# Rows of experts 2 to 8 fetched from memory by an indexed transfer, in place of products with the selection matrix

## The chip, the core and the metric

The kernel runs on one core of a Trainium2 chip. A core has a matrix engine (TensorE, PE in the rows; PEld is its loading of weights), a vector engine (VectorE, DVE), a scalar engine (ScalarE, ACT), a general engine (GpSimd, POOL), an engine that only issues transfers (SyncE, SP), and 16 DMA engines that move data between memory (HBM) and the on-chip memory (SBUF). TensorE writes to 8 banks of PSUM, which VectorE and ScalarE read. The metric is the device time of one execution in microseconds; lower is better. Before the change it is 2203.99 us, the median of 3 runs (2200.1 to 2205.16).

## The reference

The model is two blocks of two layers each, in fp32, on one sequence of 256 tokens with 1024 features. The change lies in the last stage, the mixture of experts of the last layer:

```
def swiglu(h, wg, wu, wd):
    return (jax.nn.silu(h @ wg) * (h @ wu)) @ wd

def moe(h, router, wg, wu, wd):
    logits = (h @ router).astype(jnp.float32)
    vals, idx = lax.top_k(logits, TOP_K)            # 2 of 8 experts for each token
    w = jax.nn.softmax(vals, axis=-1)
    gates = jnp.sum(jax.nn.one_hot(idx, N_EXPERTS) * w[..., None], axis=-2)
    y = jnp.zeros_like(h)
    for e in range(N_EXPERTS):
        y = y + gates[..., e:e + 1] * swiglu(h, wg[e], wu[e], wd[e])
    return y
...
    h = rmsnorm(x, ln2_g[l]) * (1.0 + sc2) + sh2
    x = x + g2 * moe(h, ...)
return rmsnorm(x, final_g)
```

Each expert has an inner width of 3072, so its three weight matrices hold 37.7 MB.

## The kernel before

The program goes through the layers one after the other; everything up to the router is left as it is but for names of semaphores. The expert stage runs from about 1307 us to 2193 us of the profiled execution. It takes the experts in order, one **pass** for each: 7 passes in a hardware loop (kind "main", `pe_pass`, `act_pass`, `dve_pass`) and one behind it (kind "last"). A further loop ("extra") serves experts with more than 128 tokens; with these inputs it does not run.

**Weights.** The weights of an expert come as 36 blocks of 128 x 2048 fp32 (1 MB each) in the order gate, gate, up, up, down, down of six chunks c = 0 to 5, where the down blocks of chunk c come behind the up blocks of chunk c + 1. SP loads a block into a ring of 4 (`load`, L2681), once the block four places ahead has been split (semaphore `taken`). ScalarE rounds the block to `weights_hi` (`moe_hi`, L2570), VectorE writes the rest, `weights_lo` = ring - hi (`moe_lo`, L2576). There are 3 slots for the split blocks; a slot comes free when TensorE has used its block (semaphore `used`). TensorE takes 12 products of 512 columns with each block (hi x hi, lo x hi, hi x lo): L2720 for gate and up, L2763 for down.

**A pass** has seven steps i = 0 to 6 (`pe_pass`): gate of chunk i, then four transposes of the product of chunk i - 1 (L2738), then up of chunk i, then down of chunk i - 1. At i = 0 the result of the expert before is scattered back to its tokens (`scatter`), and VectorE adds it up (`add_results`, L2849).

**Gather.** Each expert sees its tokens in 128 slots. `select` on VectorE (L2829, at i = 2 for the next expert) makes `Sel[token, slot]`, 1 where the token has this slot. `gather` on TensorE (L2693) multiplies the normalized rows `xn` with `Sel`: 2 x 8 fp32 products of 128 columns, which give the transposed rows of the expert in banks 0 and 2. In a main pass it stands at i = 6, between the four transposes of chunk 5 and the down blocks of chunk 5. Behind it ScalarE scales the first four feature groups (`act_gathered`, L2785), VectorE the other four (`dve_gathered`, L2836); then ScalarE rounds them to `xg_hi` (L2789) and VectorE forms `xg_lo` (L2840). TensorE's first gate product of the next pass waits for `xg_lo` (semaphore `m_xlo`).

**Order.** There is no scheduler. Each engine runs its own list of instructions in the order in which the code is written, and waits on semaphores. On ScalarE the order behind the transposes of chunk 5 is: round chunk 5 (`hT_hi`, L2808), split the next pass's block 0, scale (L2785), `xg_hi`, split block 1, round the expert's result (L2823), split block 2. On VectorE: `hT_lo` (L2872), split block 0, scale (L2836), `xg_lo`, split block 1, the rest of the result (L2898), split block 2.

Of the kernel before, what the change touches and what calls it, by code (L numbers as in the profile page):

```python
# [8 lines left out]
F32 = mybir.dt.float32  # L9
F32R = mybir.dt.float32r  # L10
I32 = mybir.dt.int32
ALU = mybir.AluOpType
# [26 lines left out]
def const_table():  # L39

    cols, at = [], 0

    def add(name, a):
        nonlocal at
        CONST[name] = (at, a.shape[1])
        cols.append(a.astype(np.float32))
        at += a.shape[1]

    i = np.arange(P)
    row, col = i[:, None], i[None, :]  # L50
# [12 lines left out]
    ang = (np.arange(T, dtype=np.float32)[:, None] * inv[None, :]).astype(np.float32)  # L63
    ang = np.tile(ang.T, (4, 1))
    add("cos", np.cos(ang))
    add("sin", np.sin(ang))
    tri = np.where(col <= row, 0.0, -BIG)

    add("causal", np.concatenate([tri, np.zeros((P, P)), tri], 1))
    add("before", (row < col) * 1.0)  # L70
    add("iota", np.tile(col, (P, 1)))
    strict, incl = (row < col) * 1.0, (row <= col) * 1.0
    add("pairmask", np.concatenate([strict, incl, strict, incl], 1))
    add("headones", (row // DH == col // DH) * 1.0)
    add("headsel", np.stack([i < DH, i >= DH], 1) * 1.0)
    add("lnx_eps", np.full((P, 1), LNX_EPS))
    add("iota8", np.tile(np.arange(8)[None], (P, 2)))
    return np.ascontiguousarray(np.concatenate(cols, 1))
# [135 lines left out]
def build(nc, a, out):  # L214
# [6 lines left out]
    with ExitStack() as ctx:  # L221
# [535 lines left out]
        with ExitStack() as stage:  # L757
            x_in = sem("x_in")
# [4 lines left out]
            with engine_programs() as block:  # L763
                @block.sync
                def _(sp):
                    sp.dma_start(cst[:, 0:EARLY], a["consts"][:, 0:EARLY]).then_inc(early_in, 16)
                    sp.dma_start(resid[:], a["x"][0].rearrange("(t p) d -> p t d", p=P)).then_inc(x_in, 16)
                    feed(sp, 3)
                    sp.dma_start(cst[:, EARLY:ROPE], a["consts"][:, EARLY:ROPE]).then_inc(cst_in, 16)
                    feed(sp, 5)  # L770
                    sp.dma_start(cst[:, ROPE:], a["consts"][:, ROPE:]).then_inc(cst_rest, 16)
                    feed(sp)
# [10 lines left out]
                def _(act):  # L783
# [3 lines left out]
                    act.wait_ge(x_in, 16)  # L787
# [849 lines left out]
        inv_clear = sem("inv_clear")  # L1637
# [15 lines left out]
        with ExitStack() as stage:  # L1653
# [59 lines left out]
            with engine_programs() as block:  # L1713
# [10 lines left out]
                def _(pool):  # L1724
                    pool.wait_ge(bonus_done, 1)
                    pool.memset(Z.rearrange("p a b -> p (a b)"), 0.0).then_inc(inv_clear, 1)
                    pool.wait_ge(inv_clear, 1)
                    pool.memset(AT[:].rearrange("p a b -> p (a b)")[:, 1024:2048:33], 1.0).then_inc(inv_clear, 1)
                    pool.memset(XT[:], 0.0).then_inc(inv_clear, 1)
# [254 lines left out]
                def _(dve):  # L1984
# [15 lines left out]
                    dve.wait_ge(inv_clear, 3)  # L2000
# [140 lines left out]
        pads_clear = sem("pads_clear")  # L2141
# [16 lines left out]
        def mixer(l, no, then, norm):  # L2158
# [5 lines left out]
            with ExitStack() as stage:  # L2164
# [22 lines left out]
                with engine_programs() as block:  # L2187
# [5 lines left out]
                    def _(pool):  # L2193
                        pool.wait_ge(summed, begun)
                        for b in bd:
                            ins = pool.memset(b[:], 0.0)
                            ins.then_inc(pads_clear, 1)
                        pool.memset(xp[:, :, 0:3], 0.0).then_inc(pads_clear, 1)
                        pool.wait_ge(pads_clear, 3 * l + 3)
# [201 lines left out]
                    def _(dve):  # L2401
# [16 lines left out]
                        def conv(i):  # L2418
                            if i == 0:
                                dve.wait_ge(pads_clear, 3 * l + 3)  # L2420
# [128 lines left out]
        m_xhi, m_xlo, m_hlo, m_oh, m_gc, m_st = (sem("m_" + n) for n in ("xhi", "xlo", "hlo", "oh", "gc", "st"))  # L2549
# [6 lines left out]
        yacc = sb("yacc", [P, TT, D])  # L2556
        E = EXPERTS
        with ExitStack() as stage:
# [20 lines left out]
            with engine_programs() as block:  # L2579
                @block.sync  # L2580
                def _(sp):
                    sp.wait_ge(summed, sums[0])
                    sp.dma_start(router[:], a["moe_router_2"][0].rearrange("(k p) n -> p k n", p=P)).then_inc(late_in, 16)

# [71 lines left out]
        with ExitStack() as stage:  # L2656
            xg = sb("xg", [P, KT, P], stage=stage)
            Sel = sb("Sel", [P, TT, P], stage=stage)
# [37 lines left out]

            def scatter(pe, s, t):
# [11 lines left out]
            def pe_pass(pe, e, n, second, span, kind):  # L2709
# [15 lines left out]
                for i in range(CH + 1):  # L2725
                    if i < CH:
                        if i >= 2:
                            pe.wait_ge(m_sg, n * CH + (i - 1))
                        up("gate", i, pb[i % 2])
# [14 lines left out]
                    if i == 0:  # L2744
# [4 lines left out]
                        ins.then_inc(m_gt, 1)  # L2749
                    if i == CH and kind == "main":  # L2750
                        gather(pe, n + 1)
# [105 lines left out]
            def dve_pass(dve, e, n, second, span, kind):  # L2857
# [5 lines left out]
                for i in range(CH + 1):  # L2863
# [10 lines left out]
                    if i < CH:  # L2874
# [5 lines left out]
                        nc.vector.tensor_tensor(hh[:, i % 2, :], sg[:, i % 2, :], pb[2 + i % 2][:], ALU.mult).then_inc(m_h, 1)  # L2880
                    if i == 0 and kind != "extra":
# [37 lines left out]
            with engine_programs() as block:  # L2919
# [15 lines left out]
                def _(pool):  # L2935
# [3 lines left out]
                    pool.memset(ST[:].bitcast(F32), 0.0).then_inc(m_st, 1)  # L2939
# [8 lines left out]
                def _(pe):  # L2948
                    gather(pe, 0)
                    pe.wait_ge(m_st, 1)  # L2950
# [69 lines left out]
```

## Time and profile before

| | |
|---|---|
| median of 3 runs | 2203.99 us (2200.1 to 2205.16) |
| the profiled execution | 2206.66 us, of which the span of the program is 2204.8 us |
| mean granted TensorE clock | 0.956 of full speed |
| TensorE busy | 2038.1 us (92%) |
| VectorE busy | 1732.8 us (79%) |
| ScalarE busy | 1252.4 us (57%) |
| GpSimd busy | 49.2 us (2%) |
| DMA | 534.07 MB, mean 242 GB/s over the span |

The first number of a row of the timeline is the start in microseconds from the start of the span, the second its length; what stands in brackets is how long the engine was idle before it, and what ended this. Products on TensorE overlap, so the length of one says less than the distance from its start to the next start. A share of busy time is a mean over stages with different limits; for this change only the expert stage counts, and in it the seven places where one pass meets the next.

### The profile page before, as it was taken

To read this page: it belongs to the slowest core of one execution; us is meant where nothing else is said; L and a number is where in the kernel's file an instruction comes from. 1 tells how busy PE (TensorE), PEld (TensorE's weight loads), DVE (VectorE), ACT (ScalarE), POOL (GpSimd) and SP (SyncE) were. 2 spreads that over 40 slices of the span, in tenths; PEclk is the share of its full clock that TensorE was granted. 3 is DMA by queue.
4 is the path that set the end of the run, shared out by engine and by line. 5 is a ranking of instruction groups with operands and counts; after the bars stand their busy time and mean duration, and the time that the engine had idled before them with its cause. 6 is when DMAs were issued, how large, how long until landed. Compare 5 with 4: busy or idle time off the path is not lost. (4 is left out here: it accounts for less than half of the span.)

```text
span 2204.8 us, 31528 instructions
## 1 busy us (share of the span) xinstructions
PE 2038.1 (92%) x12420; PEld 1778.7 (81%) x12421; DVE 1732.8 (79%) x1979; ACT 1252.4 (57%) x1262; POOL 49.2 (2%) x87
## 2 busy tenths in 40 slices
PE   6989996996789999889999869999999999999996
PEld 6879995986679988779998758888878888888885
DVE  6748886787568877677787758898889898989886
ACT  5654444441244445654345737777777777777774
POOL 0000000000000000000000000000000000000000
PEclk9999998996699998999999979999999999999998
DMA  6337862201367654268873328898999998989894
GB/s 242 134 144 276 298 247 79 96 2 40 116 227 262 254 191 139 96 238 306 306 286 139 115 77 310 342 361 341 345 340 355 338 364 338 367 331 371 331 368 177
DMA packets 79068, 534.07 MB, mean 242 GB/s; under 512 B 11648, under 2 KB 13056, under 8 KB 15216
## 3 DMA queue, kind: packets, MB, share of 16 engines
q1 hardware_dynamic: 71440, 481.04, 58.4%
q0 software_dynamic: 7376, 51.25, 6.2%
q8 instruction: 77, 1.26, 0.2%
q10 hardware_dynamic: 144, 0.26, 0.0%
q14 instruction: 31, 0.25, 0.0%
HBM read 531.47 MB, written 1.05 MB: 242 GB/s over the span
## 5 line engine op out<-in xcount | busy, mean ns | idle before, releaser
L2576 DVE TENSOR_TENSOR weights_lo<-ring,weights_hi 128x2048 fp32r<-128x2048 f32 x288 | 656.5, 2291 | 97.6 <-ACT weights_hi L2570 95.6
L2570 ACT CAST weights_hi<-ring 128x2048 fp32r<-128x2048 f32 x288 | 550.7, 1916 | 158.3 <-PE bank L2720 69.6
L659 PE MATMUL bank<-acts_hi,weights_hi 128*128 128x256 f32 x1600 | 463.6, 290 | 30.1 <-DVE weights_lo L373 11.9
L373 DVE TENSOR_TENSOR weights_lo<-ring,weights_hi 128x2048 fp32r<-128x2048 f32 x162 | 370.1, 2290 | 142.7 <-ACT weights_hi L365 141.2
L659 PE MATMUL bank<-acts_hi,weights_lo 128*128 128x256 f32 x1600 | 457.0, 286 | 0.0
L659 PE MATMUL bank<-acts_lo,weights_hi 128*128 128x256 f32 x1600 | 456.0, 285 | 0.0
L365 ACT CAST weights_hi<-ring 128x2048 fp32r<-128x2048 f32 x162 | 308.2, 1907 | 236.4 <-PE bank L659 208.2
L659 PEld LDWEIGHTS bank<-acts_hi,weights_hi 128*128 128x128 f32 x1600 | 307.9, 192 | 38.1 <-issue 17.2
L2720 PE MATMUL bank<-weights_hi,xg_hi 128*128 128x512 f32 x768 | 307.8, 401 | 6.2 <-DVE xg_lo L2840 4.2
L659 PEld LDWEIGHTS bank<-acts_lo,weights_hi 128*128 128x128 f32 x1600 | 308.0, 192 | 2.7 <-issue 1.4
L659 PEld LDWEIGHTS bank<-acts_hi,weights_lo 128*128 128x128 f32 x1600 | 307.0, 192 | 0.0
L2720 PE MATMUL bank<-weights_hi,xg_lo 128*128 128x512 f32 x768 | 302.5, 394 | 0.0
L2720 PE MATMUL bank<-weights_lo,xg_hi 128*128 128x512 f32 x768 | 300.8, 392 | 0.0
L2720 PEld LDWEIGHTS bank<-weights_hi,xg_hi 128*128 128x128 f32 x768 | 145.0, 189 | 39.0 <-issue 4.8
L2720 PEld LDWEIGHTS bank<-weights_hi,xg_lo 128*128 128x128 f32 x768 | 144.8, 189 | 32.9
L2720 PEld LDWEIGHTS bank<-weights_lo,xg_hi 128*128 128x128 f32 x768 | 145.0, 189 | 30.1
L2763 PE MATMUL bank<-weights_hi,hT_hi 128*128 128x512 f32 x384 | 119.9, 393 | 2.0 <-DVE hT_lo L2872 2.0
L2763 PE MATMUL bank<-weights_lo,hT_hi 128*128 128x512 f32 x384 | 119.4, 392 | 0.0
L2763 PE MATMUL bank<-weights_hi,hT_lo 128*128 128x512 f32 x384 | 119.0, 391 | 0.0
L1303 DVE CUSTOM_DVE_ANT_0 ada<-ada,silu_c 128x1024 f32<-128x1024 f32 x96 | 113.5, 1219 | 0.0
L690 PE MATMUL bank<-weights_hi,hid_hi_part 128*128 128x512 f32 x272 | 89.5, 403 | 1.6 <-DVE hid_lo_part L1291 1.6
L690 PE MATMUL bank<-weights_lo,hid_hi_part 128*128 128x512 f32 x272 | 87.3, 395 | 0.0
(436 smaller groups left out, 2657.7 us busy)
## 6 DMA issues: line engine op xcount, KB each, us to landing
ring<-in_experts SPq DMA_DIRECT2D x288, 1024.0 KB, 5.3
ring<-in_dense SPq DMA_DIRECT2D x162, 1024.0 KB, 4.9
ada<-in_ada POOLq DMA_DIRECT2D x48, 1024.0 KB, 5.1
silu_c<-in_c SPq DMA_DIRECT2D x3, 512.0 KB, 5.7
resid<-in_x SPq DMA_DIRECT2D x1, 1024.0 KB, 6.8
out<-resid SPq DMA_DIRECT2D x2, 512.0 KB, 2.6
cst<-in_consts SPq DMA_DIRECT2D x1, 649.5 KB, 8.6
kh<-in_rwkv_g SPq DMA_DIRECT2D x1, 512.0 KB, 7.7
```

Of the source, the lines that this page charges most:

```text
L365: nc.scalar.copy(split[0][:, n % SPLITS, :], ring[:, n % RING, :]).then_inc(hi_ready, 1)
L373: nc.vector.tensor_tensor(split[1][:, n % SPLITS, :], ring[:, n % RING, :], split[0][:, n % SPLITS, :].bitcast(F32), ALU.subtract).then_in ...
L659: ins = nc.tensor.matmul(bank[:, f * T:(f + 1) * T], split[w][:, m % SPLITS, k * 256 + f * P:k * 256 + (f + 1) * P], acts[x][:, k, :], sta ...
L690: ins = nc.tensor.matmul(pb[4 + 2 * t + h][:], src[x][:, tile + f, t * P:(t + 1) * P], split[w][:, m % SPLITS, f * D + h * 512:f * D + (h ...
L1303: ins = nc.vector.tensor_tensor_reduce(out=w, in0=w, in1=silu_c[:], op0=ALU.mult, op1=ALU.add, scale=1.0, scalar=0.0, accum_out=mods[:, l, ...
L2570: nc.scalar.copy(split[0][:, (moe_first + j) % SPLITS, :], ring[:, slot, :]).then_inc(hi_ready, 1)
L2576: nc.vector.tensor_tensor(split[1][:, at, :], ring[:, (moe_first + j) % RING, :], split[0][:, at, :].bitcast(F32), ALU.subtract).then_inc( ...
L2720: ins = nc.tensor.matmul(bank[:], xp[x][:, 4 * half + k, :], split[w][:, slot, k * 512:(k + 1) * 512], start=(half == 0 and k == 0 and w + ...
L2763: ins = nc.tensor.matmul(pb[6 + b][:], hT[x][:, c % 2, q * P:(q + 1) * P], split[w][:, slot, f * D + b * 512:f * D + (b + 1) * 512], start ...
```

## The change

The normalized rows `xn` are also written to a tensor in memory, `kept_rows`, by two transfers of 512 KB on SP's queue, before the routing. The gather of expert 1 stays as it is. For experts 2 to 8:

- at i = 3 of the pass before, behind the up blocks of chunk 3, `find_rows` forms on TensorE the 128 row numbers: two fp32 products of `Sel` with a column of token numbers (a new constant of two columns), one column wide, in bank 0. VectorE copies them to `rows_at` as integers;
- GpSimd waits for this copy (`row_read`) and issues one indexed transfer of 128 rows of 4 KB from `kept_rows` to the SBUF tile `rows`;
- at i = 6, where the gather stood, `turn_rows` waits for the transfer (`rows_in`) and transposes the eight feature groups of `rows` into banks 0 and 2, with the same two increments of `m_gath`;
- gate of chunk 4, which writes bank 0, also waits for `row_read`.

Some semaphores are put together under one name (`rows_moved`, `cleared`).

```
+    add("token", np.stack([i, i + P], 1))
...
+                    sp.wait_ge(normed, normed_made[0])
+                    for t in range(TT):
+                        sp.dma_start(kept_rows[t * P:(t + 1) * P, :], xn[:, t, :]).then_inc(rows_moved, 16)
...
+            def find_rows(pe, n):
+
+                pe.wait_ge(m_sel, n + 1)
+                pe.wait_ge(m_sg, n * CH - (CH - 3))
+                for t in range(TT):
+                    ins = nc.tensor.matmul(pb[0][:, 0:1], Sel[:, t, :], const("token", t, 1), start=(t == 0), stop=(t == 1))
+                ins.then_inc(row_found, 1)
+
+            def turn_rows(pe, n):
+
+                pe.wait_ge(rows_in, n * 16)
+                for b in range(2):
+                    for k in range(4):
+                        f = 4 * b + k
+                        ins = nc.tensor.transpose(pb[2 * b][:, k * P:(k + 1) * P], rows[:, f * P:(f + 1) * P], ident)
+                    ins.then_inc(m_gath, 1)
...
+                        if i == 4 and kind == "main":
+                            pe.wait_ge(row_read, n + 1)
                         up("gate", i, pb[i % 2])
...
+                    if i == 3 and kind == "main":
+                        find_rows(pe, n + 1)
                     if i == CH and kind == "main":
-                        gather(pe, n + 1)
+                        turn_rows(pe, n + 1)
...
+                    if i == 3 and kind == "main":
+                        dve.wait_ge(row_found, n + 1)
+                        nc.vector.tensor_copy(rows_at[:], pb[0][:, 0:1]).then_inc(row_read, 1)
...
-                    pool.memset(ST[:].bitcast(F32), 0.0).then_inc(m_st, 1)
+                    pool.memset(ST[:].bitcast(F32), 0.0).then_inc(cleared, 1)
+                    pool.wait_ge(rows_moved, 48)
+                    for e in range(E - 1):
+                        pool.wait_ge(row_read, e + 1)
+                        pool.indirect_dma_start(rows[:], None, kept_rows, bass.IndirectOffsetOnAxis(ap=rows_at[:].bitcast(U32), axis=0)).then_inc(rows_in, 16)
```

TensorE at i = 6 of a main pass, before: the transposes of chunk 5, the gather (16 products), the first down products.

```order
L2738 MATMUL bank<-cst,mhh 128x128 [waits m_h]
L2738 MATMUL bank<-cst,mhh 128x128 x3
L2688 REGISTER_ALU
L2693 MATMUL bank<-Sel,xn 128x128 [waits m_sel]
L2693 MATMUL bank<-Sel,xn 128x128 x15
L2674 REGISTER_ALU [waits m_hlo]
L2763 MATMUL bank<-weights_hi,hT_hi 128x512 [waits taken]
```

The same place in the changed kernel, whose lines have other numbers (L2766 is L2738 of before, L2793 is L2763).

```order
L2766 MATMUL bank<-cst,mhh 128x128 [waits m_h]
L2766 MATMUL bank<-cst,mhh 128x128 x3
L2716 REGISTER_ALU
L2720 MATMUL bank<-cst,rows 128x128 [waits rows_in]
L2720 MATMUL bank<-cst,rows 128x128 x7
L2683 REGISTER_ALU [waits m_hlo]
L2793 MATMUL bank<-weights_hi,hT_hi 128x512 [waits taken]
```

Sixteen products have become eight transposes; what stands ahead and behind is the same.

TensorE at i = 3 of a main pass, before: the last up product of chunk 3, and the first down products of chunk 2.

```order
L2720 MATMUL bank<-weights_hi,xg_hi 128x512
L2720 MATMUL bank<-weights_lo,xg_hi 128x512
L2720 MATMUL bank<-weights_hi,xg_lo 128x512
L2674 REGISTER_ALU [waits m_hlo]
L2763 MATMUL bank<-weights_hi,hT_hi 128x512 [waits taken]
```

The same place in the changed kernel (L2746 is L2720 of before).

```order
L2746 MATMUL bank<-weights_hi,xg_hi 128x512
L2746 MATMUL bank<-weights_lo,xg_hi 128x512
L2746 MATMUL bank<-weights_hi,xg_lo 128x512
L2708 REGISTER_ALU
L2709 ISA [waits m_sel]
L2711 MATMUL bank<-cst,Sel 128x1 [waits m_sg]
L2711 MATMUL bank<-cst,Sel 128x1
L2683 REGISTER_ALU [waits m_hlo]
L2793 MATMUL bank<-weights_hi,hT_hi 128x512 [waits taken]
```

The two products of one column stand between the up and the down blocks. GpSimd's list in the expert stage of the changed kernel; before, it ends with the memset of `ST`.

```order
L2971 MEMSET moe_hi 128x1024
L2971 MEMSET moe_lo 128x1024
L2972 MEMSET ST 128x256
L2976 DMA rows<-kept_rows,rows_at 128x1024 [waits row_read,rows_moved]
L2976 DMA rows<-kept_rows,rows_at 128x1024 [waits row_read] x6
```

Seven transfers are new on GpSimd's queue, and nothing stands behind them there.

## Rows read from the trace of the kernel before

**Rows 1.** Busy time by pass: start:end, length, engines with counts, clock, DMA share, GB/s
```profile
1428.00:1536.00 108.00, 108.00 (x502) 89.19 (x502) 95.63 (x63) 81.35 (x59) 0.00 (x0) 1.00 0.91 352
```

**Rows 2.** Timeline of TensorE where pass 1 meets pass 2
```profile
1419.23 0.60 PE L2738 MATMUL bank<-cst,mhh 128*128 128x128 f32 x4
1419.66 3.74 PE L2693 MATMUL bank<-Sel,xn 128*128 128x128 f32 x32
1423.15 0.70 PE L2763 MATMUL bank<-weights_hi,hT_hi 128*128 128x512 f32 x2
...
1428.75 0.39 PE L2720 MATMUL bank<-weights_hi,xg_hi 128*128 128x512 f32 x1
```

**Rows 3.** Timeline of ScalarE at the same place
```profile
1419.86 0.58 ACT L2808 CAST hT_hi<-bank 128x512 fp32r<-128x512 f32 x1 [1.28 <-PE bank L2738]
1420.34 1.90 ACT L2570 CAST weights_hi<-ring 128x2048 fp32r<-128x2048 f32 x1
...
1425.89 1.05 ACT L2789 CAST xg_hi<-xg 128x1024 fp32r<-128x1024 f32 x1 [2.23 <-DVE xg L2836]
...
1429.02 1.08 ACT L2823 CAST moe_hi<-bank 128x512 fp32r<-128x512 f32 x2 [0.27 <-PE bank L2763]
```

**Rows 4.** Timeline of VectorE at the same place
```profile
1422.28 2.29 DVE L2576 TENSOR_TENSOR weights_lo<-ring,weights_hi 128x2048 fp32r<-128x2048 f32 x1 [0.77 <-ACT weights_hi L2570]
...
1426.97 1.23 DVE L2840 TENSOR_TENSOR xg_lo<-xg,xg_hi 128x1024 fp32r<-128x1024 f32 x1 [1.11 <-ACT xg_hi L2789]
```

**Rows 5.** Timeline where pass 7 meets pass 8: VectorE, then TensorE
```profile
2077.25 1.23 DVE L2840 TENSOR_TENSOR xg_lo<-xg,xg_hi 128x1024 fp32r<-128x1024 f32 x1 [1.12 <-ACT xg_hi L2789]
2078.53 0.50 PE L2720 MATMUL bank<-weights_hi,xg_hi 128*128 128x512 f32 x1
```

**Rows 6.** Timeline at the seventh block of pass 2: VectorE, then TensorE
```profile
1445.51 4.49 DVE L2576 TENSOR_TENSOR weights_lo<-ring,weights_hi 128x2048 fp32r<-128x2048 f32 x2
...
1447.86 0.50 PE L2720 MATMUL bank<-weights_hi,xg_hi 128*128 128x512 f32 x1
```

**Rows 7.** ScalarE's waits for DMA in passes 3, 4, 5, 7: total, times, longest
```profile
ACT weights_hi L2570 <- DMA ring<-in_experts: 14.4, 15, 2.8
ACT weights_hi L2570 <- DMA ring<-in_experts: 16.3, 16, 2.7
ACT weights_hi L2570 <- DMA ring<-in_experts: 4.4, 4, 2.4
ACT weights_hi L2570 <- DMA ring<-in_experts: 10.0, 9, 2.5
```

**Rows 8.** DMA from 1675 to 1740 us, in pass 4
```profile
DMA packets 3256, 23.76 MB, mean 366 GB/s; under 512 B 356, under 2 KB 356, under 8 KB 356
```

**Rows 9.** Timeline of TensorE in the routing: small fp32 products
```profile
1303.56 0.57 PE L2603 MATMUL bank<-w,cst 128*128 128x8 f32 x2
1303.99 0.57 PE L2604 MATMUL bank<-w,cst 128*128 128x8 f32 x2
```

**Rows 10.** Busy time by stretch, columns as in rows 1
```profile
1272.00:1274.00 2.00, 0.07 (x1) 0.00 (x0) 1.86 (x3) 1.06 (x2) 0.00 (x0) 1.00 0.00 0
1274.00:1276.00 2.00, 1.71 (x7) 1.42 (x8) 0.89 (x2) 2.00 (x3) 0.00 (x0) 1.00 0.00 0
...
1302.00:1304.00 2.00, 0.89 (x5) 0.89 (x5) 1.58 (x11) 0.20 (x1) 0.00 (x0) 0.50 0.00 0
```

**Rows 11.** Timeline of VectorE: a small copy; one row-scaling at two places
```profile
1299.90 0.17 DVE L2622 COPY lg<-bank 128x16 f32<-128x16 f32 x1 [5.21 <-PE bank L2596]
...
949.14 0.75 DVE L497 TENSOR_SCALAR xn<-resid,stat 128x1024 f32<-128x1024 f32 x1
...
1287.31 2.36 DVE L497 TENSOR_SCALAR xn<-resid,stat 128x1024 f32<-128x1024 f32 x1
```

**Rows 12.** Timeline of GpSimd: the memset before the routing
```profile
1287.33 1.80 POOL L2588 MEMSET yacc<- 128x2048 f32 x1 [114.61 <-DVE resid L715]
```

**Rows 13.** The page's DMA issues: size of one, median us from issue to landing
```profile
ada<-in_ada POOLq DMA_DIRECT2D x48, 1024.0 KB, 5.1
```

More of the change, by code:

```diff
@@ L11 @@
 I32 = mybir.dt.int32
+U32 = mybir.dt.uint32
 ALU = mybir.AluOpType
@@ L757, in build @@
         with ExitStack() as stage:
-            x_in = sem("x_in")
+            rows_moved = sem("rows_moved")
             early_in = sem("early_in")
@@ L766, in _ @@
                     sp.dma_start(cst[:, 0:EARLY], a["consts"][:, 0:EARLY]).then_inc(early_in, 16)
-                    sp.dma_start(resid[:], a["x"][0].rearrange("(t p) d -> p t d", p=P)).then_inc(x_in, 16)
+                    sp.dma_start(resid[:], a["x"][0].rearrange("(t p) d -> p t d", p=P)).then_inc(rows_moved, 16)
                     feed(sp, 3)
@@ L786, in _ @@
                     nc.scalar.activation(stat[:, 8:9], const("rms_eps"), ACT.Sqrt)
-                    act.wait_ge(x_in, 16)
+                    act.wait_ge(rows_moved, 16)
                     norm.act_rows(act)
@@ L1636, in build @@
         ad_done, ad_read, be_done, be_read, be_masked = (sem(n) for n in ("ad_done", "ad_read", "be_done", "be_read", "be_masked"))
-        inv_clear = sem("inv_clear")
+        cleared = sem("cleared")
         bonus_out = sem("bonus_out")
@@ L1725, in _ @@
                     pool.wait_ge(bonus_done, 1)
[L1726 to L1729, printed above, removed]
+                    pool.memset(Z.rearrange("p a b -> p (a b)"), 0.0).then_inc(cleared, 1)
+                    pool.wait_ge(cleared, 1)
+                    pool.memset(AT[:].rearrange("p a b -> p (a b)")[:, 1024:2048:33], 1.0).then_inc(cleared, 1)
+                    pool.memset(XT[:], 0.0).then_inc(cleared, 1)
                 @block.tensor
@@ L1999, in _ @@
                     dve_step.wait(dve)
-                    dve.wait_ge(inv_clear, 3)
+                    dve.wait_ge(cleared, 3)
                     for j in range(31):
@@ L2140, in build @@
         lru_in = sem("lru_in")
-        pads_clear = sem("pads_clear")
         win_read = sem("win_read")
@@ L2196, in _ @@
                             ins = pool.memset(b[:], 0.0)
-                            ins.then_inc(pads_clear, 1)
-                        pool.memset(xp[:, :, 0:3], 0.0).then_inc(pads_clear, 1)
-                        pool.wait_ge(pads_clear, 3 * l + 3)
+                            ins.then_inc(cleared, 1)
+                        pool.memset(xp[:, :, 0:3], 0.0).then_inc(cleared, 1)
+                        pool.wait_ge(cleared, 3 * l + 6)
                         for b, name in zip(bd, ("gate_a_w_2", "gate_x_w_2")):
@@ L2419, in conv @@
                             if i == 0:
-                                dve.wait_ge(pads_clear, 3 * l + 3)
+                                dve.wait_ge(cleared, 3 * l + 6)
                                 dve.wait_ge(win_read, 10 * l + X1 + 1)
@@ L2548, in build @@
         m_t, m_ht, m_oe, m_sc, m_y = (sem("m_" + n) for n in ("t", "ht", "oe", "sc", "y"))
-        m_xhi, m_xlo, m_hlo, m_oh, m_gc, m_st = (sem("m_" + n) for n in ("xhi", "xlo", "hlo", "oh", "gc", "st"))
+        m_xhi, m_xlo, m_hlo, m_oh, m_gc = (sem("m_" + n) for n in ("xhi", "xlo", "hlo", "oh", "gc"))
         routed = sem("routed")
@@ L2556, in build @@
         yacc = sb("yacc", [P, TT, D])
+        rows_at = sb("rows_at", [P, 1], I32)
+        kept_rows = nc.dram_tensor("kept_rows", (T, D), F32).ap()
+        row_found, rows_in = sem("row_found"), sem("rows_in")
+        row_read = sem("row_read")
         E = EXPERTS
@@ L2657, in build @@
             xg = sb("xg", [P, KT, P], stage=stage)
+            rows = sb("rows", [P, D], stage=stage)
             Sel = sb("Sel", [P, TT, P], stage=stage)
@@ L2949, in _ @@
                     gather(pe, 0)
-                    pe.wait_ge(m_st, 1)
+                    pe.wait_ge(cleared, 10)
                     all_passes(pe, pe_pass)
```

## Prediction, made before the changed kernel was run

> **What bounds the kernel now.** I read the busy time by pass first, then the timeline of the three busy engines where one pass meets the next, then ScalarE's waits pass by pass. In a pass without disturbance TensorE is busy all of its 108 us, with the DMA engines at 0.91 [rows 1]: TensorE is the bound, the transfers follow closely. Between two passes TensorE runs, one behind the other, the four transposes of chunk 5, the gather, the last 24 down products, and then the first gate product of the next expert [rows 2]. Beside this runs a chain that starts at the same transposes and needs no result of the gather at its start: ScalarE rounds chunk 5 at 1419.86 us (it had waited for the transposes) and splits the next expert's first block from 1420.34; VectorE finishes that split from 1422.28, scales its half, ScalarE rounds `xg_hi` from 1425.89 (it waited 2.23 us for VectorE), and VectorE forms `xg_lo` from 1426.97 to 1428.20 [rows 3, 4]. The first gate product, which needs `xg_lo`, starts at 1428.75 [rows 2]. So the two paths are almost equally long: the gather ends long before either engine wants its banks.
>
> **What goes at TensorE.** From the gather to the first down product are 1423.15 - 1419.66 = 3.49 us; four transposes take 1419.66 - 1419.23 = 0.43 us [rows 2], so the eight new ones 0.86 us. That takes 2.63 us off TensorE's path at each of seven places, 18.4 us in all. But the other chain hangs on order, not on the gather: on both engines a block's split stands ahead of the scaling, and its times stay. At the last of the seven places TensorE started 0.05 us behind the end of `xg_lo` (2077.25 + 1.23 = 2078.48, then 2078.53 [rows 5]); it can come no earlier there. At the first place it came 0.55 us behind, so it can come 0.50 us earlier, at 1428.25. By the same two rows the seven places, from the first to the last, give 0.50, 0.49, 0.08, 0.36, 0.50, 0.51 and 0: 2.4 us in all. The other 16 us turn into waits: TensorE is through with the down products at 1419.66 + 0.86 + 5.60 = 1426.12 and waits 2.1 us for `xg_lo`.
>
> Of the 2.4 us a part is lost again within the pass. At its seventh block VectorE ends its split at 1445.51 + 2.29 = 1447.80, and TensorE starts at 1447.86 [rows 6]: there VectorE sets the pace. Its run begins with splits by ScalarE that come behind the rounding of the result at 1429.02, and that had waited only 0.27 us for TensorE [rows 3]. So about 0.27 us are kept at the four places like the first, about 0.1 at the fourth, none at the third and the last: **-1.2 us** (bounds 0 and -2.4).
>
> **What is added on TensorE.** `find_rows` is two fp32 products of one column. The trace has no such product; the nearest are fp32 products of 8 columns in the routing, 1303.99 - 1303.56 = 0.43 us apart [rows 9], at a granted clock of 0.50 [rows 10]. The place at i = 3 has clock 1.00 [rows 1], so 0.22 us each. The gather bears this out: its 16 products, also at full clock, take 3.49 / 16 = 0.22 us each. Two are 0.43 us a pass; bounds are 0 (where TensorE would have waited for weights anyway) and 0.86 us (as in the routing). They stand in the stretch in which TensorE is the bound, so nothing hides them: 0.43 us in each of the passes 1, 2 and 6, **+1.3 us**; in the other four they fall into the wait of the next part.
>
> **What is added on the DMA engines.** Each of the seven transfers moves 128 rows of 4 KB, 0.524 MB, in the middle of the stream of weights. From the copy of the row numbers to its use are 14 blocks at 5.60 / 2 = 2.80 us [rows 2], 39 us, and a transfer of twice the size on GpSimd's queue landed in 5.1 us [rows 13], so TensorE does not wait for the transfer itself. What it does is to push weights back. In passes 3, 4 and 7 ScalarE waits 14.4, 16.3 and 10.0 us for blocks to land, and 4.4 us in pass 5 [rows 7]; in pass 4 the engines moved 366 GB/s for 65 us on end [rows 8], less than the 375 GB/s (1.049 MB in 2.80 us [rows 2]) that TensorE would use. There 0.524 MB cost 0.524 / 366e-6 = 1.43 us each. I take 1.43 us in passes 3 and 4, and 1.0 in passes 5 and 7, which run short of weights for a part of the time: **+4.9 us**. In passes 2 and 6 the same view has no wait for DMA at all, and in pass 1 a short one at its start; blocks lie ready there, and the delay is taken up. Bounds: 0 (a pause between two passes makes up for all) and 7 x 1.43 = 10.0 us.
>
> By the Trainium skill (DMA: Bandwidth & Descriptors, section "Issuing engines are not separate DMA queues") transfers from all engines run on the same 16 DMA engines and interleave. By that the new queue brings no bandwidth of its own, and the term stays; with a path of its own it would be 0, and the sum +0.1 us. No row here shows the two queues at once in this stage.
>
> **What costs nothing.** VectorE's copy is 0.17 us [rows 11], behind work that ends later than `find_rows`; VectorE has 108 - 95.6 = 12.4 us idle in a pass [rows 1]. Without that cover it is 7 x 0.17 = 1.2 us. Gate of chunk 4 waits for this copy only behind the two down blocks (5.6 us). The two writes of `xn` go out before the routing, when the DMA engines stand still (share 0.00 at 1302 us [rows 10]); behind them on SP's queue is the load of the expert's fifth block, which waits for a split on VectorE behind the routing; if that cover were gone, 1 MB at 366 GB/s is 2.9 us, once. Nothing stands behind the transfers on GpSimd's queue.
>
> **Sum.** -1.2 + 1.3 + 4.9 = +5.0 us. The profiled execution took 2206.66 us (2204.8 of span and 1.9 around it), so the same execution with the change is 2211.7 us. The median shown is 2203.99, 2.7 us lower, and I carry the difference over to it: **2209 us**. What a measurement of this kernel can tell from no change is about 0.2%, 4.4 us: faster is below 2199.6, slower above 2208.4.
>
> **Rivals.**
> - *The transfers are hidden* (chance 0.24). For it: in passes 1, 2 and 6 there are no waits for DMA, and between passes the ring fills again. Against it: rows 7. Then -1.2 + 7 x 0.43 = +1.8 us, 2206 us on the median.
> - *VectorE is held by GpSimd* (0.14). The same row-scaling takes 0.75 us at 949 us and 2.36 us at 1287 us [rows 11], where a GpSimd memset of 1.80 us ran from 1287.33 [rows 12]: an instruction of GpSimd can hold one of VectorE. If forming and issuing the indexed transfer does that to a split, VectorE loses up to 1.6 us at i = 3 or 4. Half of it is taken up by VectorE's idle time there, so 0.8 us a pass reach TensorE: 2209 + 7 x 0.8 = 2215 us. The rule for it in the Trainium skill (SBUF — State Buffer, section "Who interferes with whom") is that a VectorE instruction with two inputs from SBUF, as the split is, blocks against a GpSimd instruction that reads SBUF; whether an indexed transfer counts as one, no row here shows.
> - *TensorE's clock falls in the new wait* (0.04). A wait of 2.1 us at each place might bring it to 1.2 GHz, as the longer idle time ahead of the routing did (0.50 [rows 10]). Against it: at 1272 us TensorE did 0.07 us of work in 2 us and the clock stayed at 1.00 in this stretch and the next [rows 10]. If each wait cost 3 us of half speed, 1.5 us each, the time is 2209 + 10 = 2219 us.
> - *The gather was the bound* (0.06). If ScalarE and VectorE get ahead in the new wait and the chain shortens with it, the 2.63 us count in full: 7 x (0.43 - 2.63) = -15.4 us, with the transfers -10.5: 2193 us. Against it: the chain's splits stand ahead of the scaling in both lists, and the first of them starts right behind the transposes [rows 3, 4]; it decides only if that order did not hold.
> - My forecast, 2204 to 2215 us, has the remaining 0.52.
>
> That the change does not do what it says I leave out: the list of TensorE shows transposes in place of products.
>
> **Chances and range.** Slower by over 0.2%: a good half of the forecast (0.31), all of the held VectorE and the clock (0.18), and a little of the hidden transfers (0.03), 0.52. Faster: the fourth rival and the spread of the runs (2200.1 to 2205.2), 0.08. Within: 0.40. The range goes from 2200 to 2219 us: it leaves out the fourth rival and what lies beyond a held VectorE.
>
> **What would show it.** Right: at the seven places TensorE waits some 2 us for `xg_lo` (L2840 of before); the transposes come close behind those of chunk 5; the chain from the rounding of chunk 5 to `xg_lo` keeps its 8.3 us; two products at i = 3 of 0.2 us each; in passes 3, 4 and 7 longer waits of ScalarE for DMA behind the transfer. Wrong: `xg_lo` ends earlier relative to the transposes of chunk 5 than the 8.3 us; splits on VectorE longer than 2.29 us beside GpSimd; a wait of TensorE for `rows_in`; a granted clock below 1.00 in the passes.

## The result: 10 us slower, and the profile after

The changed kernel takes 2214.61 us (median of 8 runs, 2211.64 to 2216.62), the kernel before 2204.57 beside it (8 runs): ratio 1.0042, 95% interval 1.0028 to 1.0056. The profiled execution took 2213.8 us with a span of 2212.0. The forecast was 2209 (2200 to 2219), slower the likeliest.

A pass without disturbance, one in which no engine waits for weights to land, grew from 107.44 us (pass 2 of before) to 109.04 (passes 2 to 7 of after lie between 108.99 and 109.08); these are distances between first gate products. The busy times of one pass, columns as in [rows 1]:

```profile
1430.00:1538.00 108.00, 107.09 (x478) 86.09 (x478) 95.00 (x63) 79.56 (x59) 2.79 (x1) 1.00 0.90 350
```

Against [rows 1] TensorE has lost its gather, GpSimd has 2.79 us of one indexed transfer, and TensorE idles by 0.9 us. The clock stays at 1.00. TensorE where pass 1 meets pass 2, which answers to [rows 2]:

```profile
1420.77 0.60 PE L2766 MATMUL bank<-cst,mhh 128*128 128x128 f32 x4
1421.20 1.04 PE L2720 MATMUL bank<-cst,rows 128*128 128x128 f32 x8
1423.14 0.73 PE L2793 MATMUL bank<-weights_hi,hT_hi 128*128 128x512 f32 x2 [0.90 <-DVE hT_lo L2902]
...
1429.86 0.49 PE L2746 MATMUL bank<-weights_hi,xg_hi 128*128 128x512 f32 x1 [0.86 <-DVE xg_lo L2870]
```

ScalarE and VectorE there ([rows 3, 4]):

```profile
1421.40 0.59 ACT L2838 CAST hT_hi<-bank 128x512 fp32r<-128x512 f32 x1 [1.32 <-PE bank L2766]
...
1427.42 1.05 ACT L2819 CAST xg_hi<-xg 128x1024 fp32r<-128x1024 f32 x1 [2.23 <-DVE xg L2866]
```
```profile
1422.32 0.68 DVE L2902 TENSOR_TENSOR hT_lo<-bank,hT_hi 128x512 fp32r<-128x512 f32 x1
1423.82 2.29 DVE L2581 TENSOR_TENSOR weights_lo<-ring,weights_hi 128x2048 fp32r<-128x2048 f32 x1 [0.82 <-ACT weights_hi L2575]
...
1428.51 1.23 DVE L2870 TENSOR_TENSOR xg_lo<-xg,xg_hi 128x1024 fp32r<-128x1024 f32 x1 [1.11 <-ACT xg_hi L2819]
```

From the start of `hT_hi` to the end of `xg_lo` are 1429.74 - 1421.40 = 8.34 us, as before (1419.86 to 1428.20 [rows 3, 4]). There are two new waits, not one: TensorE waits for `hT_lo`, which the gather had covered, and for `xg_lo`. TensorE's waits from the end of pass 1 on, first of before and then of after (total us, times, longest):

```profile
PE bank L2763 <- DVE hT_lo L2872: 2.0, 2, 1.8
PE bank L2720 <- DVE weights_lo L2576: 1.9, 3, 0.8
PE bank L2720 <- DVE xg_lo L2840: 0.3, 1, 0.3
```
```profile
PE bank L2793 <- DVE hT_lo L2902: 8.1, 8, 1.8
PE bank L2746 <- DVE xg_lo L2870: 6.1, 7, 0.9
```

Without the 1.8 us in the last pass, which before has too, these are 12.4 us, against the 18.4 us that were to come off TensorE's path; they can't be the loss. It lies in the products that the change doesn't touch. First and last of 24 gate products that run without a wait, before and after:

```profile
2051.09 0.39 PE L2720 MATMUL bank<-weights_hi,xg_hi 128*128 128x512 f32 x1
...
2056.36 0.40 PE L2720 MATMUL bank<-weights_hi,xg_lo 128*128 128x512 f32 x1
```
```profile
2040.60 0.39 PE L2746 MATMUL bank<-weights_hi,xg_hi 128*128 128x512 f32 x1
...
2045.96 0.39 PE L2746 MATMUL bank<-weights_hi,xg_lo 128*128 128x512 f32 x1
```

5.27 / 23 = 229 ns from start to start before, 5.36 / 23 = 233 ns after. Over all gate and up products of the stage (2142 and 2141 distances) the median is 229 and 234 ns, the same in all eight passes, the last one too, which has neither new instructions nor a transfer. The dense stages before it keep their 232 ns. The mean grows from 229.4 to 233.2 ns; on the 432 products of a pass that is 1.6 us.

In the allocations of the two programs the tile of row numbers takes 32 bytes and the tile of fetched rows 4096, ahead of the other tiles of the stage. So `xg_hi`, `xg_lo`, `hT_hi` and `hT_lo`, each loaded into TensorE as the operand past which the weights stream, begin 4128 bytes later. I count a place as the remainder of its start, in bytes of a partition, divided by 256 ("modulo 256"): 64 before, 96 after. The weights (`weights_hi`, `weights_lo`) stay at 128.

### The profile page after: what moved, and what is told of

The parts are those of the page before. It is cut to its first block and busy times, and to the rows that moved or that the text cites. A ratio compares the mean times of both kernels' runs of the same rounds, so it can differ in the third digit from the quotient of the medians.

```text
span 2212.0 us, 31286 instructions
## 1 busy us (share of the span) xinstructions
PE 2033.3 (92%) x12280; PEld 1759.7 (80%) x12281; DVE 1734.0 (78%) x1986; ACT 1251.2 (57%) x1262; POOL 68.1 (3%) x94
## 5 line engine op out<-in xcount | busy, mean ns | idle before, releaser
L2746 PE MATMUL bank<-weights_hi,xg_hi 128*128 128x512 f32 x768 | 309.4, 403 | 10.2 <-DVE xg_lo L2870 10.2
L2746 PE MATMUL bank<-weights_lo,xg_hi 128*128 128x512 f32 x768 | 304.1, 396 | 0.0
L2746 PE MATMUL bank<-weights_hi,xg_lo 128*128 128x512 f32 x768 | 304.0, 396 | 0.0
L2746 PEld LDWEIGHTS bank<-weights_hi,xg_hi 128*128 128x128 f32 x768 | 144.7, 188 | 47.3 <-issue 12.1
L2746 PEld LDWEIGHTS bank<-weights_hi,xg_lo 128*128 128x128 f32 x768 | 144.6, 188 | 35.3
L2746 PEld LDWEIGHTS bank<-weights_lo,xg_hi 128*128 128x128 f32 x768 | 144.8, 189 | 32.2
L2793 PE MATMUL bank<-weights_hi,hT_hi 128*128 128x512 f32 x384 | 122.1, 399 | 8.1 <-DVE hT_lo L2902 8.1
L2793 PE MATMUL bank<-weights_lo,hT_hi 128*128 128x512 f32 x384 | 120.7, 395 | 0.0
L2793 PE MATMUL bank<-weights_hi,hT_lo 128*128 128x512 f32 x384 | 120.7, 395 | 0.0
L2793 PEld LDWEIGHTS bank<-weights_hi,hT_hi 128*128 128x128 f32 x384 | 70.7, 188 | 26.5 <-DVE weights_lo L2581 8.3
```

The costliest lines, as they stand in the source:

```text
L2746: ins = nc.tensor.matmul(bank[:], xp[x][:, 4 * half + k, :], split[w][:, slot, k * 512:(k + 1) * 512], start=(half == 0 and k == 0 and w + ...
L2793: ins = nc.tensor.matmul(pb[6 + b][:], hT[x][:, c % 2, q * P:(q + 1) * P], split[w][:, slot, f * D + b * 512:f * D + (b + 1) * 512], start ...
```

## The experiments

All ratios are to runs of the kernel before on the same chip; "pass" is the shortest of passes 2 to 7 of the profiled execution, "ns" the median distance of gate and up products. The chips differ: the kernel before took 2207.82 us beside e1 to e4, 2209.23 beside e5 to e8, 2210.38 beside e9 and e10, and 2211.83 beside e11 and e12, so times are compared through the ratios. These differ by up to 0.1% from the quotients of the medians. e7, e11 and e12 have the 64 bytes of e2.

| Run | xg_hi mod 256 | ns | pass, us | time, us | ratio (95%) |
|---|---|---|---|---|---|
| before | 64 | 229 | 107.44 | 2204.57 | 1 |
| after | 96 | 234 | 108.99 | 2214.61 | 1.0042 (1.0028 to 1.0056) |
| e1 before, +32 bytes | 96 | 234 | 109.04 | 2216.20 | 1.0046 (1.0029 to 1.0064) |
| e2 after, 64 bytes | 128 | 227 | 106.93 | 2203.73 | 0.9987 (0.9974 to 1.0001) |
| e3 e2 without transfers | 128 | 227 | 106.97 | 2207.10 | 1.0005 (0.9991 to 1.0020) |
| e4 before, half the gather | 64 | 229 | 106.98 | 2205.12 | 0.9992 (0.9978 to 1.0007) |
| e5 before, +64 bytes | 128 | 227 | 106.86 | 2203.79 | 0.9975 (0.9963 to 0.9988) |
| e6 after, 128 bytes | 192 | 233 | 109.04 | 2217.28 | 1.0031 (1.0021 to 1.0042) |
| e7 rows turned earlier | 128 | 227 | 105.89 | 2200.86 | 0.9952 (0.9936 to 0.9968) |
| e8 after, 192 bytes | 0 | 232 | 108.70 | 2218.06 | 1.0031 (1.0018 to 1.0044) |
| e9 before, weights +32 too | 96 (weights 160) | 229 | 107.47 | 2208.83 | 0.9983 (0.9970 to 0.9996) |
| e10 before, two gaps | 96, hT_hi 128 | 234, down 227 | 108.48 | 2210.62 | 1.0003 (0.9987 to 1.0018) |
| e11 hidden units ahead | 128 | 227 | 104.65 | 2195.23 | 0.9931 (0.9908 to 0.9955) |
| e12 e11 without transfers | 128 | 227 | 105.74 | 2195.99 | 0.9933 (0.9915 to 0.9951) |

**e1: the address alone.**

```
 yacc = sb("yacc", [P, TT, D])
+spare = sb("spare", [P, 8])
```

> The kernel before, with an unused 32-byte tile put ahead of the expert stage's tiles. No instruction is added or moved; the gathered rows and the down projection's activations (xg_hi, xg_lo, hT_hi, hT_lo) begin 32 bytes later, at an odd multiple of 32 as in the changed kernel. Theory A (the address of the loaded operand sets the pace of the 512-column products): their start-to-start spacing goes from 229 ns to about 234 ns in all eight passes, 36 blocks of 12 at +0.05 us each is +1.7 us per pass, +14 us at most, less what passes that wait for transfers hide: about 2215 (2212 to 2219). Rival B (the new instructions of the pass, or where the code lies, slow the products): nothing changes, 229 ns and 2204 us.

A tile of 32 bytes that nothing uses makes the kernel before as slow as the changed one. Its pace, first and last of 24 gate products: (2047.06 - 2041.69) / 23 = 233 ns.

```profile
2041.69 0.39 PE L2721 MATMUL bank<-weights_hi,xg_hi 128*128 128x512 f32 x1
...
2047.06 0.39 PE L2721 MATMUL bank<-weights_hi,xg_lo 128*128 128x512 f32 x1
```

Rival B falls. Since e1 and after run at one pace, their difference, block by block, is the change itself. In pass 7: +0.43 us at the two blocks behind `find_rows` (0.35 and 0.08), -1.55 at the block in which transposes stand for the gather, +0.96 at the last block (the wait for `xg_lo`), +0.11 at the first; all others within 0.01. Sum -0.05 us; passes 3 to 6 give -0.03, +0.04, -0.02 and +0.01.

**e2, e3: the change at a better address, with and without the transfers.**

```
-rows_at = sb("rows_at", [P, 1], I32)
+rows_at = sb("rows_at", [P, 16], I32)[:, 0:1]
...  (e3 besides)
-    pool.indirect_dma_start(rows[:], None, kept_rows, ...).then_inc(rows_in, 16)
+pool.memset(rows[:], 0.0).then_inc(rows_in, 1)
```

> The changed kernel with the tile of row numbers 64 bytes wide in place of 4 (which take 32), so that xg_hi, xg_lo, hT_hi and hT_lo begin at multiples of 64 again, and with no other edit. Theory A: spacing 229 ns again, passes of about 107.3 us where no transfer is late, and with the transfers at their limit about 2204 (2199 to 2209), the time without the address effect. Rival B: 234 ns and 2214 us as the changed kernel.

> As the changed kernel with 64 bytes for the row numbers, and without the seven indexed transfers: the tile of fetched rows is cleared once at the stage's start and its eight transposes wait for that alone, so the rows of experts 2 to 8 are left out of the result. Products that find the row numbers, their copy, the transposes and the first store of the rows to memory all stay. Theory C (the transfers take time from the weights' transfers, the term of 4.9 us of the forecast): 4 to 6 us below the kernel with the transfers. Rival D (hidden: the weights that wait are the transfers' own limit, and 3.5 MB beside 300 MB in the stage shows little): within 2 us of it.

e2 takes back all of the loss, and the pace is better than the 229 ns expected: (2053.82 - 2048.60) / 23 = 227 ns.

```profile
2048.60 0.39 PE L2746 MATMUL bank<-weights_hi,xg_hi 128*128 128x512 f32 x1
...
2053.82 0.39 PE L2746 MATMUL bank<-weights_hi,xg_lo 128*128 128x512 f32 x1
```

Without the transfers (e3) the time does not fall; it is 3.4 us higher, with intervals that overlap, and ScalarE's waits for weights in passes 2 to 7 are 43.7 us against 39.5. Theory C, a term of the forecast, falls; rival D stands.

**e4: half the gather.**

```
-def gather(pe, n):
+def gather(pe, n, tiles=TT):
...
-        for t in range(TT):
+        for t in range(tiles):
...  (pe_pass)
-gather(pe, n + 1)
+gather(pe, n + 1, 1)
```

> The kernel before, whose gather between two passes makes the products of the first 128 tokens alone (8 products of fp32, 1.75 us in place of 3.5), so that a row of the second 128 tokens is left out of the result. Theory E (the gather covers the split of the hidden units and the chain of the gathered rows, so what it gives up becomes waits): TensorE waits longer for hT_lo ahead of the last down product and for xg_lo ahead of the first gate product, and of 1.75 us per meeting 1.0 or less is kept, at seven places 0 to 7 us, and less than that in passes that wait for transfers: 2198 to 2204. Rival F (TensorE is the bound at the meeting): all 1.75 us, seven times, 12 us: 2192.

Of 1.75 us per meeting the undisturbed pass keeps 0.3 to 0.5 (107.44 to between 106.98 and 107.13); most of the rest shows as a wait for `xg_lo`:

```profile
1534.15 0.49 PE L2720 MATMUL bank<-weights_hi,xg_hi 128*128 128x512 f32 x1 [0.92 <-DVE xg_lo L2840]
```

Theory E holds, rival F falls: at the meeting the chain of the gathered rows is as long as TensorE's path, and the gather was its cover.

**e5, e6, e8: other addresses.**

```
+spare = sb("spare", [P, 16])                    # e5, in before, behind yacc
+rows_at = sb("rows_at", [P, 32], I32)[:, 0:1]   # e6, in after
+rows_at = sb("rows_at", [P, 48], I32)[:, 0:1]   # e8, in after
```

> The kernel before, with an unused 64-byte tile ahead of the expert stage's tiles and no other edit: xg_hi, xg_lo, hT_hi and hT_lo move from multiples of 64 that are not multiples of 128 to multiples of 128, where the second run's changed kernel had them with 227 ns per product. Theory A (the address sets the pace): spacing 227 ns in place of 229, undisturbed passes 432 x 0.002 = 0.9 us shorter than before's 107.44, so 106.6; what the passes that wait for transfers give back takes some of it: 2200 (2196 to 2205). Rival B2 (227 came from the changed instructions, not from the address): 229 ns and the time before.

> The changed kernel with 128 bytes for the row numbers: the four tiles lie at odd multiples of 64, as in the kernel before. This is the change alone, at the pace of the kernel before. Theory A: 229 ns, undisturbed passes 107.0 + 0.9 = 107.9, the time 2204 to 2209: the sum of what the change does apart from addresses is between -0.2% and +0.2%. Rival B2: 227 ns again as with 64 bytes, or 234. Rival G (the change alone costs the 5.0 us that the forecast summed up, with the transfers' 4.9): 2209 or more.

> The changed kernel with 192 bytes for the row numbers: the four tiles begin at multiples of 4096 bytes. It asks whether the address goes on helping past multiples of 128. Theory A with steps only up to 128 bytes: 227 ns and 2204 (2199 to 2209) as with 64 bytes. Rival A2 (every doubling of the alignment helps): 226 ns or less, 2203 or less.

In e5 the pace is 227 ns, as theory A said. e6 and e8 missed: an odd multiple of 64 gave 229 ns in before, 233 in e6, and a multiple of 4096 gave 232 in e8. So neither "multiples of 64" nor "the more aligned the better" is the rule. What e6 was to show, the change at the pace of before, it can't show; e1 beside after and e5 beside e2 do. The rows of e6 (5.37 / 23) and e8 (5.33 / 23):

```profile
2044.23 0.40 PE L2746 MATMUL bank<-weights_hi,xg_hi 128*128 128x512 f32 x1
...
2049.60 0.40 PE L2746 MATMUL bank<-weights_hi,xg_lo 128*128 128x512 f32 x1
```
```profile
2040.27 0.39 PE L2746 MATMUL bank<-weights_hi,xg_hi 128*128 128x512 f32 x1
...
2045.60 0.39 PE L2746 MATMUL bank<-weights_hi,xg_lo 128*128 128x512 f32 x1
```

**e9, e10: against what, and whose address.** Both in the kernel before.

```
+spare = sb("spare", [P, 8])                     # e9
 split = [sb(n, ...) for n in ("weights_hi", "weights_lo")]
...
+spare = sb("spare", [P, 8], stage=stage)        # e10
 xp = [sb(z, ...) for z in ("xg_hi", "xg_lo")]
+spare2 = sb("spare2", [P, 8], stage=stage)      # e10
 hT = [sb(z, ...) for z in ("hT_hi", "hT_lo")]
```

> The kernel before, with an unused 32-byte tile ahead of the split weights (weights_hi, weights_lo), so that these and everything behind them, xg_hi to hT_lo too, begin 32 bytes later. The six kernels so far gave, by where xg_hi begins modulo 256 bytes with the weights at 128: 0: 232 ns, 64: 229, 96: 234, 128: 227, 192: 233. Multiples of 64 alone, the first form of theory A, don't sort these. Theory A3 (what counts is the loaded operand's place against that of the split weights that stream past it; here both move, and their distance stays that of the kernel before): 229 ns in the expert stage and a time near before, 2204 to 2211. Theory A4 (the loaded operand's own place modulo 256 counts, 96 here): 234 ns, 2213 to 2220. The dense stages before it may move too, as all their tiles lie 32 bytes later.

> The kernel before, with an unused 32-byte tile ahead of xg_hi and another one ahead of hT_hi: xg_hi and xg_lo, which the gate and up products load, lie at 96 modulo 256, hT_hi and hT_lo, which the down products load, at 128; the tiles ahead of xg_hi (xg, Sel, ST, msg, mhh) stay. Theory A (a product's pace hangs on its own loaded operand's address): 234 ns for gate and up, 227 for down in the same passes, 24 blocks of 36 at +0.05 and 12 at -0.03 us: about +0.9 us per undisturbed pass, 2208 to 2215. Rival I (the address of another tile of the stage, or of all of them, sets one pace for the stage): the same spacing for all three.

In e9 `xg_hi` lies at 96, where e1 and after had 234 ns, but the weights moved with it, and the pace is that of before: (2042.35 - 2037.09) / 23 = 229 ns. Theory A3 holds, A4 falls. The dense products that load `hid_hi_part` agree: both operands lie 32 bytes later in e9, and their median stays at 232 ns.

```profile
2037.09 0.39 PE L2721 MATMUL bank<-weights_hi,xg_hi 128*128 128x512 f32 x1
...
2042.35 0.40 PE L2721 MATMUL bank<-weights_hi,xg_lo 128*128 128x512 f32 x1
```

In e10 two paces stand side by side in one chunk: gate, 24 products from the first row to the second, (2125.36 - 2120.00) / 23 = 233 ns; the down products ahead of them come in twos, 2119.53 - 2119.08 = 0.45 us for two (median of the stage 227 ns).

```profile
2119.08 0.61 PE L2765 MATMUL bank<-weights_lo,hT_hi 128*128 128x512 f32 x2
2119.53 0.62 PE L2765 MATMUL bank<-weights_hi,hT_lo 128*128 128x512 f32 x2
2120.00 0.39 PE L2722 MATMUL bank<-weights_hi,xg_hi 128*128 128x512 f32 x1
...
2125.36 0.40 PE L2722 MATMUL bank<-weights_hi,xg_lo 128*128 128x512 f32 x1
```

Rival I falls: each product goes by its own operand. The undisturbed pass is 108.48 (1.04 longer; 0.9 expected), and yet the median is no different from before. Where the cost went is not shown: the execution that was profiled took 2218.74 us, the longest of the ten, and in its passes 2 to 7 ScalarE waited longer for weights than in before (60.6 us against 45.1).

**e7, e11, e12: the order that the change allows.** With the gather gone, `hT_lo` and `xg_lo` must come earlier. e7 puts the transposes of the last hidden units and of the fetched rows between the halves of chunk 4's down products, and scales the rows ahead of the split of block 36 (blocks are counted from 0, so this is the next pass's first); e11 also splits the hidden units ahead of the split of block 35, the last of the pass.

```
 ins.then_inc(used, 1)                    # pe_pass, down
+if half == 0 and c == CH - 2 and kind == "main":
+    turn(CH - 1)
+    turn_rows(pe, n + 1)
...                                       # dve_pass, act_pass alike
-lo_to(first_use["down", CH - 1, 1] + 2)
 if kind == "main":
     dve_gathered(dve, n + 1)             # scaling alone
+lo_to(first_use["down", CH - 1, 1] + 2)  # e11: + 1, and block 35 in it
+dve_rest(dve, n + 1)                     # xg_lo
```

> The changed kernel with 64 bytes for the row numbers, and its order at the meeting of two passes changed: the transposes of the last hidden units and of the fetched rows stand between the two halves of the down products of chunk 4, no longer ahead of those of chunk 5, and ScalarE and VectorE scale the fetched rows ahead of the split of the next pass's first block, not behind it. Theory E (the removed gather had covered the split of the hidden units and the chain of the fetched rows; the two waits of 0.9 us each per meeting are what is left uncovered): both waits go at seven places, undisturbed passes fall from 107.0 to about 105.2 us, and with passes that wait for transfers oftener the time is 2190 to 2198. Rival H (the transfers' limit decides the stage, 301 MB at some 348 GB/s): the waits go, those for weights grow by as much, 2200 to 2204.

> The seventh run's order once more, with one thing put right that its trace shows: its wait for the last hT_lo (0.94 us at one place) stayed, since VectorE splits weights block 35 (2.29 us) ahead of hT_lo. Here ScalarE and VectorE split the last hidden units and scale the fetched rows ahead of block 35's and 36's splits. Theory E (the waits are a matter of order alone): that wait goes too, undisturbed passes fall from 105.9 to about 104.8 us; the transfers then bind oftener (the seventh run's passes of 107.7 to 108.5 us are such), so of 1.1 us x 7 perhaps half is kept: 2194 to 2199. Rival H (the transfers' limit decides): the waits turn into later weights, the time stays at 2199 to 2203.

> The kernel beside it in this call, without the seven indexed transfers (the tile of fetched rows is cleared once, so the rows of experts 2 to 8 are left out of the result); products that find the row numbers, copies and transposes stay. It asks for the transfers' price where TensorE is quickest and the weights bind most. Theory C (each pushes the next weights back by 1.0 to 1.4 us, the forecast's term): 4 to 10 us below its neighbour. Rival D (the transfers are hidden in the 9% of the time that the queues idle): within 3 us of its neighbour.

In e7 the wait for `xg_lo` went and the one for `hT_lo` stayed (7.0 us in passes 2 to 7), because a split stood ahead of it on VectorE:

```profile
1853.67 2.29 DVE L2581 TENSOR_TENSOR weights_lo<-ring,weights_hi 128x2048 fp32r<-128x2048 f32 x1 [0.36 <-ACT weights_hi L2575]
1855.88 0.68 DVE L2917 TENSOR_TENSOR hT_lo<-bank,hT_hi 128x512 fp32r<-128x512 f32 x1
```

2200.86 lies in rival H's range, but the kernel before took 2209.23 on that chip; the ratio of 0.9952 on the 2204.57 from which both ranges were made is 2194, theory E's. TensorE's waits for weights did grow too, from 1.3 us in e2 to 3.5 us in passes 2 to 7, so each has a part. (By the quotient of the medians it would be 2196 us, theory E's too.) In e11 both waits are gone; TensorE's waits in passes 2 to 7 are, in full:

```profile
PE bank L2795 <- DVE weights_lo L2581: 0.9, 2, 0.5
PE bank L2746 <- DVE weights_lo L2581: 0.5, 2, 0.3
```

and at a meeting the order is

```profile
1734.40 0.60 PE L2754 MATMUL bank<-cst,mhh 128*128 128x128 f32 x4
1734.84 1.04 PE L2720 MATMUL bank<-cst,rows 128*128 128x128 f32 x8
1735.63 0.71 PE L2795 MATMUL bank<-weights_hi,hT_hi 128*128 128x512 f32 x2
...
1744.11 0.50 PE L2746 MATMUL bank<-weights_hi,xg_hi 128*128 128x512 f32 x1
```

The shortest pass is 104.65 us, 2.28 us less than at the same address without the new order (e2), and 0.9931 (0.9908 to 0.9955) is below before, after and e2. Whether the gather, put into the same place of this order, would have gained as much was not run; 2.63 us more on TensorE and no `find_rows` (0.43 us) would make it 104.65 + 2.63 - 0.43 = 106.85 us a pass by estimate. e12 beside e11, without transfers, takes the same time: no price shows where TensorE is quickest either.

## Why the prediction came near, and where it was wrong

The time fell into the range and on the forecast's side, but not by its sum, and that is luck: its largest term, +4.9 us for the transfers, did not show, and a term that it lacked stood in its place. What failed is the step "What costs nothing", by an omission: the change allots two tiles, and I asked what they do, not what they push aside.

- **TensorE's path at the meeting (-2.4 us in all, -1.2 kept).** The mechanism was right: of the 18.4 us that were to come off, 12.4 show as waits, and the chain kept its 8.3 us. At one pace (e1 and after) a pass gains 1.55 at the transposes and loses 0.96 at the last block and 0.11 at the first, so it keeps 0.48 us per meeting, 3.4 us at seven, where my sum kept 1.2. At the quicker pace of e5 and e2 it is 0.28 us (1.48 gained, 0.99 lost at the last block, 0.21 at the first two). One detail was wrong: I had one wait of 2.1 us for `xg_lo`; it is 0.90 for `hT_lo` and 0.86 for `xg_lo`. I had left out that the first down product needs chunk 5's `hT_lo`.
- **`find_rows` (+1.3 us, 0.43 in each of three passes).** Right a pass: 0.35 + 0.08 us. But it comes in each of the passes 2 to 7, 2.6 us, as all of these are bound by TensorE in after.
- **The transfers (+4.9 us).** Wrong: e2 against e3 (0.9987 and 1.0005) and e11 against e12 (0.9931 and 0.9933) show none. The step that failed is that 0.524 MB at 366 GB/s push the weights back by 1.43 us in passes that run short of weights. That transfers share the 16 DMA engines, the rule of the Trainium skill that I weighed (DMA: Bandwidth & Descriptors, "Issuing engines are not separate DMA queues"), is not refuted: in e12's passes 2 to 7 ScalarE waited 92.3 us for weights, in e11's 38.7, so these waits change from run to run by more than the term:

```profile
ACT weights_hi L2575 <- DMA ring<-in_experts: 38.7, 40, 2.6
```
```profile
ACT weights_hi L2575 <- DMA ring<-in_experts: 92.3, 98, 2.6
```

Where the 0.524 MB fit in was not separated. A transfer landed in 8.5 us (median of 7), where the row that I took gave 5.1 for twice the size [rows 13]; no one waited for it.
- **The missing term.** The pace makes an undisturbed pass 109.04 - 107.44 = 1.60 us longer: 11.2 us in seven passes, 1.58 more in the last one (106.19 to 107.77). Back come 5.0 us in the seven passes (by which all seven together exceed seven undisturbed ones: 7.6 before, 2.7 after), with ScalarE's waits for weights in passes 2 to 7 down from 45.1 to 1.1 us; that the slower products leave the transfers time for this is the likely reason. It is the account of these two executions: the profiled one of e9, at the pace of before, exceeds its undisturbed passes by 11.2 us. The stage began 0.7 us earlier. 11.2 + 1.6 - 5.0 - 0.7 = 7.1 us, and the spans differ by 2212.0 - 2204.8 = 7.2; the medians differ by 10.0.

```profile
ACT weights_hi L2570 <- DMA ring<-in_experts: 45.1, 44, 2.8
```
```profile
ACT weights_hi L2575 <- DMA ring<-in_experts: 1.1, 1, 1.1
```

So the change itself comes to 0.0 us per undisturbed pass (+0.43 of `find_rows`, -0.48 at the meeting), and to +0.07 in e2 beside e5 (106.93 and 106.86); at equal address e1 and after (1.0046 and 1.0042) and e5 and e2 (0.9975 and 0.9987) are not told apart.

Of the rivals, "hidden transfers" had the mechanism right for its term, with 2206 us; it lacked the address too. "VectorE is held by GpSimd" would have given 2215, next to the time measured, and is refuted: beside the transfer's 2.79 us from 1491.91 the split keeps its length,

```profile
1491.56 2.28 DVE L2581 TENSOR_TENSOR weights_lo<-ring,weights_hi 128x2048 fp32r<-128x2048 f32 x1
```
```profile
1491.91 2.79 POOL L2976 DMA_INDIRECT rows<-kept_rows,rows_at  x1 [106.67 <-DVE rows_at L2913]
```

and none of the stage's 285 splits took over 2.295 us (median 2.293, before 2.292):

```profile
L2581 DVE TENSOR_TENSOR weights_lo<-ring,weights_hi x285: 2281/2293/2295, 1325.4 to 2183.0; 128x2048 fp32r<-128x2048 f32 x143
```

The numbers behind the count are the shortest, the median and the longest in ns. By the Trainium skill (SBUF — State Buffer, "Who interferes with whom") a GpSimd instruction that reads SBUF would have blocked against it; this one did not, and whether it reads SBUF in that sense no run shows. The clock stayed at 1.00, and the gather was not the bound (e4).

## What to carry to other kernels

A new tile moves every tile behind it. Ahead of explaining a small change of time by what was added, compare the pace of the instructions that nobody touched; if it moved, put the same tile into the old kernel without using it.

Work that is taken off one engine at a meeting of several chains shows what it had covered: here 2.63 us became 0.3 to 0.5. The gain came (104.65 us a pass against 106.93 at the same address) when the order behind it was made anew; in such an order small, late-needed steps go ahead of long splits.

## What the runs showed of the hardware

The pace of an fp32r product of 128x128 by 128x512, at a granted clock of 1.00, hangs on where the loaded operand begins against the streaming one, counted modulo 256 bytes: equal 227 ns (e2, e5, the down products of e10), 64 bytes below 229 (before, e9), 32 below 234 (after, e1), 64 above 233 (e6), 128 apart 232 (e8). The dense products of before that load `hid_hi_part`, which also lies 128 apart from the weights, are 232 ns apart. Those that load `heads_hi` and `heads_lo`, 32 above, are 232 to 233 (median of 92 distances 232; (142.33 - 136.97) / 23 = 233 in the rows).

```profile
136.97 0.40 PE L690 MATMUL bank<-weights_hi,heads_hi 128*128 128x512 f32 x1
...
142.33 0.40 PE L690 MATMUL bank<-weights_hi,heads_lo 128*128 128x512 f32 x1
```

A shift by 4096 bytes more changes nothing (e1 and after; e5 and e2); that the period is 256 was not tested by two runs that differ by just this. The Trainium skill (SBUF — State Buffer, "Who interferes with whom") gives TensorE two independent read ports for the two operands; by that their places would not matter to each other, and here they do, by up to 3%. Why is open: a distance of 96 either way was not tried, and `weights_hi` and `weights_lo` were never moved against each other.
